# Router logits in PSUM, GpSimd affines of two tiles, and a float32 last unit in a one-core mixture-of-experts step

**Profile.** How to read it: one execution, slowest core, us unless ns; L and a number is a source line. 1 busy time by engine, 2 the same in 40 slices (tenths; PEclk the granted TensorE clock), 3 DMA queues, 4 the chain that set the end, 5 groups by cost and what they waited for, 6 DMA issues and landing times.

```text
span 1078.0 us, 15296 instructions
## 1 busy us (share of the span) xinstructions
PE 1042.8 (97%) x5376; PEld 420.6 (39%) x5377; DVE 357.1 (33%) x675; ACT 230.0 (21%) x366; POOL 747.5 (69%) x776
## 2 busy tenths in 40 slices
PE   8999989999999999999999999999999999999983
PEld 6776443333333333333333333333333333333321
DVE  2729394333323222222322333322232322232224
ACT  1253055111111111111111111111111111111102
POOL 2001035888878888888887788888888888888851
PEclk9999999999999999999999999999999999999997
DMA  9933929999999999999999999999999999999991
GB/s 313 384 142 120 422 97 399 430 432 431 430 433 430 430 433 431 429 433 431 430 433 431 430 433 430 430 433 430 430 433 430 430 433 430 432 432 430 431 425 63
DMA packets 38601, 424.00 MB, mean 393 GB/s; under 512 B 6015, under 2 KB 6015, under 8 KB 14006
## 3 DMA queue, kind: packets, MB, share of 16 engines
q1 hardware_dynamic: 38464, 423.64, 93.3%
q10 hardware_dynamic: 118, 0.13, 0.0%
HBM read 422.33 MB, written 1.42 MB: 393 GB/s over the span
## 4 chain that ended last, share of the span: by engine, by line
DMA 50%; PE 33%; POOL 10%; DVE 4%; issue 1%; ACT 1%; POOLq 0%; SPq 0%; ACTq 0%; DVEq 0%
DMA area<-in_exp_w_up 20%; PE bank L1396 16%; DMA area<-in_exp_w_down 15%; DMA area<-in_exp_w_gate 15%; POOL ring L481 8%; PE bank L1208 6%; POOL ring L482 3%; PE bank L1228 3%; PE bank L1186 2%; PE bank L1429 1%; PE bank L1333 1%; PE bank L1350 1%; PE bank L1147 0%; PE bank L1251 0%; DVE area L1129 0%
## 5 line engine op out<-in xcount | busy, mean ns | idle before, releaser
L481 POOL COPY ring<-area 128x1024 f32<-128x1024 f32 x435 | 436.8, 1044 | 136.2 <-DMA area<-in_exp_w_down 30.6
L1396 PE MATMUL bank<-ring,mixT 128*64 128x512 f32 x2112 | 473.5, 594 | 8.1 <-POOL ring L482 7.3
L1396 PEld LDWEIGHTS bank<-ring,mixT 128*64 128x64 f32 x2112 | 147.1, 137 | 296.5 <-issue 271.6
L1396 PE MATMUL bank<-ring,unit_area 128*64 128x512 f32 x1056 | 235.3, 598 | 0.5 <-ACT unit_area L681 0.5
L482 POOL COPY ring<-area 128x1024 f32<-128x1024 f32 x145 | 151.6, 1045 | 0.0
L481 POOL COPY ring<-late_pad 128x1024 f32<-128x1024 f32 x108 | 108.6, 1045 | 29.7 <-DMA late_pad<-in_exp_w_gate 8.1
L1396 PEld LDWEIGHTS bank<-ring,unit_area 128*64 128x64 f32 x1056 | 73.3, 137 | 134.9 <-issue 132.7
L1088 DVE TENSOR_SCALAR bank<-bank 128x512 f32<-128x512 f32 x33 | 23.1, 700 | 216.7 <-PE bank L1396 215.4
L1110 DVE SCALAR_TENSOR_TENSOR bank<-bank,gate_slot,unit_area 128x512 f32<-128x512 f32 x33 | 25.0, 759 | 187.3 <-ACT unit_area L690 187.3
L679 ACT COPY mixT<-bank 128x512 f32<-128x512 f32 x32 | 18.8, 587 | 242.1 <-PE bank L1333 242.1
L1208 PE MATMUL bank<-xT,ring 128*128 128x320 f32 x256 | 70.0, 433 | 0.0
(11 more groups left out here) (281 smaller groups left out, 752.7 us busy)
## 6 DMA issues: line engine op xcount, KB each, us to landing
area<-in_exp_w_up SPq DMA_DIRECT2D x49, 2048.0 KB, 19.8
area<-in_exp_w_down SPq DMA_DIRECT2D x48, 2048.0 KB, 19.8
area<-in_exp_w_gate SPq DMA_DIRECT2D x48, 2048.0 KB, 19.7
late_pad<-in_exp_w_gate SPq DMA_DIRECT2D x12, 2048.0 KB, 19.7
late_pad<-in_exp_w_down SPq DMA_DIRECT2D x12, 2048.0 KB, 19.8
late_pad<-in_exp_w_up SPq DMA_DIRECT2D x12, 2048.0 KB, 19.8
ring<-in_w_in SPq DMA_DIRECT2D x4, 2048.0 KB, 12.1
ring<-in_exp_w_gate SPq DMA_DIRECT2D x4, 2048.0 KB, 10.5
```

The source lines that it names most:

```text
L481: g.tensor_copy(ring[:, s, c * D:(c + 1) * D], src(s)[:, c * D:(c + 1) * D])
L1396: last = mm(bank[b][side * UT:(side + 1) * UT, :], lhsT, w[:, c, side * HALF:(side + 1) * HALF], start=m == 2 and hf == 0 and c == 0, stop ...
```

**Old kernel.**

| what | before |
|---|---|
| device time, median of 3 runs | 1080.35 us |
| device time of the profiled execution | 1079.73 us |
| its span | 1078.0 us |
| TensorE busy | 1042.8 us (97%) |
| VectorE busy | 357.1 us (33%) |
| ScalarE busy | 230.0 us (21%) |
| GpSimd busy | 747.5 us (69%) |
| DMA over the span | 393 GB/s mean, 424.00 MB |
| DMA from 180 to 190 us | 430 GB/s, busy share 1.00 |
| chain that ended last | DMA 50%, TensorE 33%, GpSimd 10%, VectorE 4% |
| last weight product over, ScalarE starts on it | 1059.59 us |

**Computes.**

```python
mix, ... = _mixer(x, ...)
x = _layer_norm(DEEPNORM_ALPHA * x + mix, ln1_g, ln1_b)
logits = (xt @ router_w + router_b).astype(jnp.float32)
top_v, top_i = lax.top_k(logits, TOP_K)          # 4 of 32
gate = jax.nn.softmax(top_v, axis=-1)
...
def expert_block(args):
    xblk, e = args
    g = xblk @ wg[e] + bg[e]
    up = xblk @ wu[e] + bu[e]
    g = jnp.minimum(g, SWIGLU_LIMIT)
    up = jnp.clip(up, -SWIGLU_LIMIT, SWIGLU_LIMIT)
    glu = g * jax.nn.sigmoid(SWIGLU_ALPHA * g)
    return ((up + 1.0) * glu) @ wd[e] + bd[e]
...
x = _layer_norm(DEEPNORM_ALPHA * x + ff, ln2_g, ln2_b)
```

**Patch.** Five things are changed together. (1) The logits of a tile are worked on in place in their PSUM bank instead of in a tile of SBUF, and several operands of neighbouring small operations are taken from PSUM too. (2) GpSimd does the affine of the 64-row tile only after VectorE has done tile 0, and then does both halves of tile 1, of which VectorE did one before; the first gather takes tile 1 last, half by half. (3) Four of TensorE's bank openers, the table of units (the small matmul into one row, and the wait for it), the copy of the states and two bf16 casts of x are put behind the first gather. (4) The last unit's output is not split into three bf16 parts: ScalarE scales it once, and the combine is a float32 matmul. (5) In the second LayerNorm the 64-row tile is worked on as 128 lanes of 512 columns, its two halves of columns side by side; the first two tiles are scaled, shifted and sent out by halves of columns.

```diff
-LOGIT_BANKS = [1, 7, 3]
+LOGIT_BANKS = [1, 4, 3]
...
+        def logits(t):
+            return bank[LOGIT_BANKS[t]][:, 0:NE + 8 - TOPK]
...
             pool.wait_ge(S["norm_ok"], 1)
+            pool.wait_ge(x1_ok[0], 1)
             settle(g.tensor_tensor(x[0:UT, 2, :], x[0:UT, 2, :], ln_g[0:UT, :], ALU.mult))
             g.tensor_tensor(x[0:UT, 2, :], x[0:UT, 2, :], ln_b[0:UT, :], ALU.add).then_inc(x1_ok[2], 1)
             pool.wait_ge(x1_ok[2], 1)
             pool.wait_ge(S["norm_ok"], 2)
-            settle(g.tensor_tensor(x[:, 1, HALF:], x[:, 1, HALF:], ln_g[:, HALF:], ALU.mult))
-            settle(g.tensor_tensor(x[:, 1, HALF:], x[:, 1, HALF:], ln_b[:, HALF:], ALU.add))
-            pool.sem_inc(x1_ok[1], 1)
+            for h_ in range(2):
+                cols = slice(h_ * HALF, (h_ + 1) * HALF)
+                settle(g.tensor_tensor(x[:, 1, cols], x[:, 1, cols], ln_g[:, cols], ALU.mult))
+                g.tensor_tensor(x[:, 1, cols], x[:, 1, cols], ln_b[:, cols], ALU.add).then_inc(x1_ok[1], 1)
...
-                settle(v.match_replace(replaced[:, t, :], top_v[:, t, :], logits[:, t, :], TAKEN))
-                v.tensor_tensor(chosen[:, t, :], replaced[:, t, 0:NE], logits[:, t, 0:NE], ALU.not_equal)\
+                settle(v.match_replace(replaced[:, t, :], top_v[:, t, :], logits(t), TAKEN))
+                v.tensor_tensor(chosen[:, t, :], logits(t)[:, 0:NE], replaced[:, t, 0:NE], ALU.not_equal)\
...
-            dve.wait_ge(S["norm_ok"], 2)
-            settle(v.tensor_tensor(x[:, 1, 0:HALF], x[:, 1, 0:HALF], ln_g[:, 0:HALF], ALU.mult))
-            v.tensor_tensor(x[:, 1, 0:HALF], x[:, 1, 0:HALF], ln_b[:, 0:HALF], ALU.add).then_inc(x1_ok[1], 1)
...
-            for b in (5, 7, 4, 2):
+            for b in (5, 7):
                 open_bank(b)
-            for t in range(3):
-                pe.wait_ge(x1_ok[t], X1_SHARES[t])
+            for t in (0, 2):
+                pe.wait_ge(x1_ok[t], 1)
+            pe.wait_ge(S["exp_ok"], 2)
             pe.wait_ge(S["member_ok"], 1)
             first_gather()
-            pe.wait_ge(S["expert_col_ok"], 1)
-            mm(bank[0][0:1, 0:TABW], expert_col[0:TABW, :], ident[0:TABW, 0:TABW], start=True, stop=True)\
-                .then_inc(S["expert_psum"], 1)
+            pe.wait_ge(S["states_sb"], 1)
+            open_bank(2)
             pe.wait_ge(S["rows_ok"], 1)
             transposed(3, x_rows, "xu_psum")
+            pe.wait_ge(S["exp_ok"], 3)
+            open_bank(4)
+            pe.wait_ge(S["expert_col_ok"], 1)
+            mm(bank[1][0:1, 0:TABW], expert_col[0:TABW, :], ident[0:TABW, 0:TABW], start=True, stop=True)\
+                .then_inc(S["expert_psum"], 1)
...
+                if not more_to_come:
+                    s_.mul(y_last, bank[1][:, :], gate_slot[:, 0:1]).then_inc(S["y_ok"], 1)
+                    return
                 s_.mul(y_parts[0], bank[1][:, :], gate_slot[:, 0:1]).then_inc(S["y_hi_ok"], 1)
...
+            def last_combine():
+
+                pe.wait_ge(S["spread_ok"], n_last + 1)
+                pe.wait_ge(S["y_ok"], n_last + 1)
+                for t, (t0, n) in enumerate(TILES):
+                    for h_ in range(2):
+                        rows = slice(UT * h_, UT * h_ + UT)
+                        last = mm(sum_bank(t, h_), spread_last[rows, t * GI + 4:t * GI + 4 + n], y_last[rows, :],
+                                  start=False, stop=True, skip_group_check=True)
+                    last.then_inc(S["combined"], 1)
...
+            pair = bank[SUM_BANKS[2][0]]
+            pair_result = result[:, 2, 0:HALF]
+            dve.wait_ge(S["combined"], 3)
+            settle(v.bn_stats(stats[:, 2, 0:6], pair[:, :]))
+            settle(v.tensor_copy(stats[0:UT, 2, 6:12], stats[UT:P, 2, 0:6]))
+            settle(v.bn_aggr(mean_var[0:UT, 2, :], stats[0:UT, 2, :].rearrange("p (a b) -> p a b", b=6)))
+            settle(v.tensor_scalar(rstd[0:UT, 2:3], mean_var[0:UT, 2, 1:2], LN_EPS, None, ALU.add))
+            v.reciprocal(rstd[0:UT, 2:3], rstd[0:UT, 2:3]).then_inc(S["ln2_var"], 1)
+            settle(v.tensor_copy(mean_var[UT:P, 2, 0:1], mean_var[0:UT, 2, 0:1]))
+            settle(v.scalar_tensor_tensor(pair_result, pair[:, :], mean_var[:, 2, 0:1], pair_g,
+                                          ALU.subtract, ALU.mult))
+            dve.wait_ge(S["ln2_rstd"], 4)
+            v.scalar_tensor_tensor(pair_result, pair_result, rstd[:, 2:3], pair_b, ALU.mult, ALU.add)\
+                .then_inc(ln2_ok[2], 1)
```

More of the change, by code:

```diff
@@ L49 @@
 CONV_BANKS = [(2, 3), (4, 5), (0, 0)]
-LOGIT_BANKS = [1, 7, 3]
+LOGIT_BANKS = [1, 4, 3]
+CONST_COL, COUNT_COL = UT, 2 * 128
 SUM_BANKS = [(5, 6), (7, 4), (2, 2)]
@@ L147, in hybrid_layer @@
         ln2_g, ln2_b = (area[:, SLOTW + i * D:SLOTW + (i + 1) * D] for i in range(2))
+        pair_g, pair_b = (area[:, SLOTW + 2 * D + i * HALF:SLOTW + 2 * D + (i + 1) * HALF] for i in range(2))
         unit_area = sb("unit_area", [P, 4 * HALF])
@@ L165, in hybrid_layer @@
         const_part = carve(P, 2 * NE)
-        logit_const = carve(P, 2 * NE)
+        logit_offset = carve(P, NE)
         logit_base = carve(P, 3, NE)
@@ L194, in hybrid_layer @@
         expert_at = sb("expert_at", [1, NE], i32)
+        gate_part = sb("gate_part", [P, 3])
         bank = [ctx.enter_context(nc.psum_tensor(f"bank{i}", [P, 512], fp32)) for i in range(8)]
@@ L370, in _ @@
                     .then_inc(S["ln2_in"], 16)
+            for v, name in ((pair_g, "ln2_g"), (pair_b, "ln2_b")):
+                for h_ in range(2):
+                    sp.dma_start(v[UT * h_:UT * h_ + UT, :], a[name][:, h_ * HALF:(h_ + 1) * HALF]
+                                 .partition_broadcast(UT).rearrange("p o n -> p (o n)")).then_inc(S["ln2_in"], 16)
             for s in piece_in:
@@ L375, in _ @@
             for t, (t0, n) in enumerate(TILES):
[L376 to L379, removed]
+                for h_ in range(2):
+                    cols = slice(h_ * HALF, (h_ + 1) * HALF)
+                    sp.wait_ge(ln2_ok[t], h_ + 1 if t < 2 else 1)
+                    dst = a["y_prompt"][0, t0:t0 + n, cols] if t < 2 else \
+                        a["y_sample"].rearrange("b s d -> (b s) d")[:, cols]
+                    src = result[:, t, cols] if t < 2 else result[UT * h_:UT * h_ + UT, 2, 0:HALF]
+                    sp.dma_start(dst, src).then_inc(S["out_dma"], 16)
+            sp.wait_ge(S["out_dma"], 96)
             sp.wait_ge(S["states_dma"], 96)
@@ L457, in _ @@
             pool.wait_ge(S["norm_ok"], 2)
-            settle(g.tensor_tensor(x[:, 1, HALF:], x[:, 1, HALF:], ln_g[:, HALF:], ALU.mult))
-            settle(g.tensor_tensor(x[:, 1, HALF:], x[:, 1, HALF:], ln_b[:, HALF:], ALU.add))
-            pool.sem_inc(x1_ok[1], 1)
+            for h_ in range(2):
+                cols = slice(h_ * HALF, (h_ + 1) * HALF)
+                settle(g.tensor_tensor(x[:, 1, cols], x[:, 1, cols], ln_g[:, cols], ALU.mult))
+                g.tensor_tensor(x[:, 1, cols], x[:, 1, cols], ln_b[:, cols], ALU.add).then_inc(x1_ok[1], 1)
+            pool.wait_ge(x1_ok[1], 2)
             pool.wait_ge(S["out_psum"], 4)
@@ L491, in _ @@
             move_pads(NE - 1, slice(NE - 2, NE - 1), lambda s: pad_of(NE - 1, s), range(3))
-            pool.wait_ge(S["ln2_in"], 32)
+            pool.wait_ge(S["ln2_in"], 96)
             for t in range(2):
-                pool.wait_ge(S["ln2_scaled"], t + 1)
-                g.tensor_tensor(result[:, t, :], result[:, t, :], ln2_b[:, :], ALU.add).then_inc(ln2_ok[t], 1)
+                for h_ in range(2):
+                    cols = slice(h_ * HALF, (h_ + 1) * HALF)
+                    pool.wait_ge(S["ln2_scaled"], 2 * t + h_ + 1)
+                    g.tensor_tensor(result[:, t, cols], result[:, t, cols], ln2_b[:, cols], ALU.add)\
+                        .then_inc(ln2_ok[t], 1)
         @block.scalar
@@ L633, in _, with high_part @@
             normed(1)
-            states_copied()
             for i, t in enumerate(NORM_ORDER):
+                if i == 2:
+                    states_copied()
                 act.wait_ge(S["top_ok"], i + 1)
-                s_.activation(exps[:, t, :], logits[:, t, 0:NE], ACT.Exp, bias=gsum[:, t:t + 1])\
+                s_.activation(exps[:, t, :], logits(t)[:, 0:NE], ACT.Exp, bias=gsum[:, t:t + 1])\
                     .then_inc(S["exp_ok"], 1)
-            act.wait_ge(S["out_psum"], 4)
-            for t, (t0, n) in enumerate(TILES):
+            def high_part(t):
+                n = TILES[t][1]
                 act.wait_ge(x1_ok[t], X1_SHARES[t])
                 s_.copy(x_parts[3 * t][0:n, :], x[0:n, t, :]).then_inc(S["hi_ok"], 1)
+            act.wait_ge(S["out_psum"], 4)
+            high_part(0)
             act.wait_ge(S["gathered"], 1)
@@ L649, in _ @@
             s_.copy(xTu, bank[3][:, :]).then_inc(S["xu_ok"], 1)
+            high_part(1)
+            high_part(2)
             for t in range(2):
@@ L696, in _ @@
             unit(n_last, False)
```

(85 more changed lines are left out.)

26 lines of the change are left out of this document (12 added, 14 removed).

**After the run.** New time over old: 0.996, so close to no change.

The changed kernel took 1074.91 us (median of 8 runs, 1072.55 to 1077.92), the kernel before 1079.67 us (8 runs, 1077.45 to 1083.0): 4.8 us less, a ratio of 0.996 with a 95% interval of 0.9947 to 0.9973. The forecast time of 1074.0 us and its range hold the measured one; the likeliest class, faster by over 0.5%, was not reached.

A forecast was written before the change was run, and what follows sets the result against it. The expert-weight stream, at full rate from about 160 us, was taken to set the end: its resumption, plus the bytes, plus the tail. 1080.35 - 3.2 (head) - 3.1 (tail) = 1074.0 us, range 1071.0 to 1077.5.

The forecast's parts named there:

- the head: Routing up to the first reload of expert weights: this reload should come about 3.2 us earlier, showing in full.
- the tail: Behind the last weight: statistics 2.0 us earlier, 64-row tile 3.3 us for 4.9, less 0.5 for one more issue; about 3.1 us.
- the stretches that were to go: In routing, VectorE's second affine and a choice of 32 columns, both slow beside GpSimd, should lose 2.1 and 1.1 us.

The follow-up runs named there:

- the tail part alone: The kernel before with only the float32 last unit, the 64-row tile on 128 lanes and outputs by halves (parts 4 and 5): 1075.52 us, ratio 0.9965.
- the head part alone: The whole change with the combine in three bf16 parts and the old second LayerNorm put back (parts 1 to 3 only): 1075.32 us, ratio 0.9962.

**Why the prediction was right, and where it was not.**

The time was forecast at 1074.0 us, the sum of 3.2 us from the head (routing up to the first reload, the load that puts the next expert's weights into the ring) and 3.1 us from the tail (behind the last weight). It came out at 1074.91 us against 1079.67. The main cause of the gain is the tail: from ScalarE's first operation on the last product to the end it takes 15.67 us instead of 18.41, and the traces of nine kernels, the two and seven variants of them, agree on it: 15.65 to 15.73 us in five with the new tail, 18.41 to 19.12 us in four with the old one. The head is worth about 1.1 us by the traces: in the three kernels with the old head that were traced, the last weights were issued 908.76, 908.90 and 909.65 us after the load of expert 0's last down half, an instant ahead of the head, in the four with the new head unaltered 907.78 to 908.28 (means 909.10 and 907.96). The times do not settle the shares: the tail part put in alone took 1075.52 us and the head part alone 1075.32 us, each nearly the gain of both together.

Head, as far as the first reload: the mechanism held and the size was near. The reload was to come 3.2 us earlier and came 2.79 us earlier. VectorE's second affine operation takes 3.36 us beside GpSimd's and 1.28 us now that GpSimd waits for it; with that wait removed again it took 3.26 us and the reload came 1.92 us later. The Trainium skill, page "GPSIMD Engine Reference", section "Key points", says that GpSimd shares its SBUF interfaces with VectorE and contends with VectorE instructions that have two SBUF inputs; the traces agree, with 3.36 against 1.28 us for such an instruction. The rest of the 2.79 us, of which the router's operands in PSUM are one part, was not isolated by a run. Of the stretches that were to go, one was partly lost again: the products that rank the chosen pairs waited 1.0 us for TensorE's warming matmuls, whose results are unused and of which the change has eight instead of four.

The step that failed is that a saving on the way to the first reload should show in full, and nothing between that and the last weight should matter. The forecast took every microsecond of an earlier first reload for one of an earlier end, since the weights move at full rate from there on. But the first two reloads are only 4 MB, and the third waits for other work: ScalarE's scalings of x into the sum banks, which end 166.79 us into the span behind casts that themselves wait for VectorE. Measured from the load of expert 0's last down half, that chain came forward by 0.94 us (47.99 to 47.05) and the first reload by 2.79, so the third one follows after 10.54 us instead of 8.69, the DMA falls to 314 GB/s for 3 us, and the stream up to the last weights grows by 1.96 us. So the term of 3.2 us for the head was worth 1.1. VectorE's bookkeeping kept the chain back: it began 2.66 us earlier, lost 0.88 us mostly beside GpSimd's longer work, and 0.84 us waiting for the table of units, whose matmul the change puts behind the first gather. With ScalarE's scalings moved ahead of the casts, and nothing else, the third reload came after 8.62 us, the stream was 1.61 us shorter and the kernel took 1071.58 us.

Tail: mechanism right, size a little large, 2.74 us for 3.1. The first statistics start 1.83 us earlier behind the last product (2.0 forecast). The 64-row tile on 128 lanes was to take 3.3 us to its first output issue and took 3.99 (1063.49 to 1067.48) where the kernel before has 4.88, above all through a copy of six values a row that took 0.89 us and ended with the first half of GpSimd's addition of tile 1; a copy of one value a row, a little later, took 0.15 us. The second output issue of that tile, put at 0.5 us, cost nothing: from the first issue to the end it takes 3.32 us, and 3.35 before.

The clock was not in the forecast at all. In the kernel before the last down product ran for 3 us at half of the full clock and took 8.55 us, in the kernel after 7.09. Four warming matmuls ahead of it gave the kernel before 7.09 us too and 1078.29 us instead of 1080.18, with an interval that also holds no gain. Three traces of six without these matmuls have the dip: the kernel before, the tail part alone and the head part alone. The three without it all hold the whole change. The recorded runs point the same way, with a mean granted clock of 0.993 to 0.995 in the twelve of the tail part alone and 0.995 or 0.996 in the eight of the whole change, whose tail is the same. Why the change would bear on it no run shows, for the same waits of 1.53 and 0.50 us precede the product in all six. The Trainium skill, page "TensorE: Matmul & The Clock Gate", section "What's actually happening", says that the watch on activity that sets the clock runs freely, and that one kernel's runs differ in how many matmuls are slow; no kernel was traced twice here, so no run here shows that. By how much the clock enters the 4.8 us stays open: head and tail make 3.9 by the traces, and the rest, 0.9 us, is within the interval of the times.

So it is luck in part that the forecast total came near. Head and tail together fell short by 2.4 us (2.1 and 0.4). Against that, the median of the kernel before was 0.7 us lower over eight runs than over the three that the forecast started from (1079.67 for 1080.35), and 0.9 us came from outside head and tail, from the clock or the scatter of the runs. With the head at its measured 1.1 us the forecast sum would have been 4.2 us, short of the 5.4 us that 0.5% is, and the chance of 0.60 for faster by over 0.5% would not have stood.

**What to carry to other kernels.**

When a stream of transfers is what sets the end, moving its first transfer forward is worth only as much as the second and third can follow: ask what releases each of them, and bring that forward by as much. VectorE and GpSimd working on SBUF side by side both lost here (3.36 and 3.22 us instead of 1.28 and 2.35), so they were better taken in turn; where that is not possible, an operand in PSUM may help (a choice of experts took 0.19 us beside GpSimd, and 1.27 with both operands in SBUF). Behind the last transfer everything is serial, and there exactness got in one operation beats a cheaper one that needs three operations of preparation: with a float32 matmul the first statistics came 2.07 us behind the last product, with three bf16 parts 3.90. And a part of a change is better judged by an interval inside a trace than by a median, when the runs scatter by more than the part is worth.

**What the runs showed of the hardware.**

- A VectorE instruction with two SBUF inputs, 1.28 us alone, took 3.36 and 3.26 us beside tensor operations of GpSimd, and one of 8 columns 0.88 us, until GpSimd's ended; the next two of its kind took 0.15 and 0.16. GpSimd's own took 3.22 and 3.21 us beside it instead of 2.35. A choice of experts took 1.27 and 0.43 us beside GpSimd with its logits in SBUF, and 0.19 us all three times beside GpSimd with its logits in PSUM; no run moved that operand alone.
- A VectorE copy with one SBUF input (64 rows of six values) took 0.89 us and ended as GpSimd's instruction did; a copy of one value a row took 0.15 us beside the next one.
- Waits of TensorE of 1.53 and 0.50 us, with 1 us of matmuls between them, were followed by 3 us at half clock in three of six traces. Filled with matmuls, they were followed by none in three of three. In the two of these three that keep the old tail the clock fell a little later, in the matmuls behind 3 us of idle time: at their start in one, where the first statistics came 0.64 us later (4.54 for 3.90), in their second half in the other.
- The start of nearly the same instruction sequence, up to 120 us, differed by 5.3 us between nine traces, more than the change is worth.
